# Adding the causal block mask by a one-row matmul instead of a memset of the scores

### What does this kernel compute?

```python
def mla_attention(q_nope, q_rope, k_nope, k_rope, v, mask):
    s = (jnp.einsum('bqhd,bkhd->bhqk', q_nope, k_nope)
         + jnp.einsum('bqhd,bkd->bhqk', q_rope, k_rope)).astype(jnp.float32) * MLA_SCALE
    if mask is not None:
        s = jnp.where(mask[None, None], s, NEG)
    p = jax.nn.softmax(s, axis=-1)
    return jnp.einsum('bhqk,bkhd->bqhd', p.astype(v.dtype), v)
...
        key_chunk = jnp.arange(T) // CHUNK

        def one_block(args):
            qn, qr, i = args
            q_chunk = (i * QBLOCK + jnp.arange(QBLOCK)) // CHUNK
            mask = key_chunk[None, :] <= q_chunk[:, None]
            return mla_attention(qn, qr, k_nope, kr_all, v_mla, mask)
```

### Which lines change?

The memset ahead of each row maximum of the prompt jobs is gone. In its place TensorE closes each job's sum of scores with one more matmul into the last 64 columns: its weights are one row of 128 (1 for the first 64 query rows, 0 for the others), its data one row of 64 times NEG, both bf16, so that NEG is added to the corner and 0 to the other rows. The constant that holds the masks grows from 256 to 448 columns, and the count of linked VectorE steps per layer falls from 227 to 195. The `stop` mark of a job's last bank moves to the new matmul.

```diff
--- before.py
+++ after.py
@@ -202,7 +202,7 @@
 SCALAR_STEPS = steps(SCALAR_ORDER, range(0, HEADS * NBLK, 2), [n for n in range(NUNITS) if COPIER[n] == 0])
 VECTOR_STEPS = steps(VECTOR_ORDER, range(1, HEADS * NBLK, 2), [n for n in range(NUNITS) if COPIER[n] == 1])
 N_STORES = 5
-DVE_STEPS, ACT_STEPS = 227, 57
+DVE_STEPS, ACT_STEPS = 195, 57
 
 
 class Signal:
@@ -322,7 +322,7 @@
     sink = sm("sink", [P, 2, HEADS])
     nsink = sm("nsink", [P, 2, HEADS])
     state = sm("state", [P, 2, 2 + 2 * NB])
-    masks = sm("masks", [8, 2 * P], BF16)
+    masks = sm("masks", [8, 3 * P + CH], BF16)
     edge = sm("edge", [P, 2 * CH], BF16)
     mean = sm("mean", [P, TILES])
     rstd = sm("rstd", [P, TILES])
@@ -347,7 +347,7 @@
     qst = [at(f"qst{i}", a, [P, 2, 2, P], F32R) for i, a in enumerate((SPL_AT + 13312, H_AT + 70656))]
     qr_lo = at("qr_lo", SPL_AT + 15360, [P, 2, P], F32R)
     masks_f = at("masks_f", ZT_AT, [8, masks.shape[1]])
-    own8, block_mask = masks[:, 0:P], masks[:, P:2 * P]
+    own8, block_mask, half_rows, band_mask = masks[:, 0:P], masks[:, P:2 * P], masks[:, 2 * P:3 * P], masks[:, 3 * P:]
 
     psum = nc.alloc_psum_tensor("psum", [P, 8, 512], F32)
     modw = [[at(f"modw{half}{i}", H_AT + 18432 * half + 36864 * i, [P, 4, 2, 512]) for i in range(2)] for half in range(2)]
@@ -1233,7 +1233,7 @@
                             half = HALVES[i % 2]
                             latent_queries(1)
                             pe.matmul(out[:, 0:w], qa[:, i, tile(t)], ckvT[:, 0:w], start=True, stop=False)
-                            mm = pe.matmul(out[:, 0:w], qr[half, i // 2, tile(t)], krT[half, 0:w], start=False, stop=True)
+                            pe.matmul(out[:, 0:w], qr[half, i // 2, tile(t)], krT[half, 0:w], start=False, stop=False)
                         elif i == 0:
                             pe.wait_ge(key_lo.sem, key_lo.at(lane.layer, 2))
                             pe.wait_ge(q_st.sem, q_st.at(lane.layer, t - SPLIT_FROM + 1))
@@ -1243,7 +1243,9 @@
                                                         (qa_lo[t % 2][:, i, :], ckv_hi),
                                                         (qst[t % 2][:, i % 2, i // 2, :], kr_hi),
                                                         (qst[t % 2][:, i % 2, i // 2, :], kr_lo))):
-                                mm = pe.matmul(out[:, a:b], q, k[:, a:b], start=(n == 0), stop=(n == 4))
+                                pe.matmul(out[:, a:b], q, k[:, a:b], start=(n == 0), stop=(n == 4 and b < w))
+                        mm = pe.matmul(out[:, w - CH:w], half_rows[0:1, :], band_mask[0:1, :],
+                                       start=False, stop=True)
                     else:
                         pe.wait_ge(mlc_in[t].sem, mlc_in[t].at(lane.layer, 16 * 3))
                         pe.wait_ge(qas_ok.sem, qas_ok.at(lane.layer, 2))
@@ -2019,9 +2021,6 @@
                 def maxima(j):
                     s = slot_of(j)
                     dve.wait_ge(score.sem, score.at(lane.layer, j + 1))
-                    if GROUP_OF[j]["kind"] == "mla_p":
-                        w = job_width(j)
-                        lane.link(dve.memset(s_view(j)[0:CH, w - CH:w], NEG))
                     lane.link(dve.tensor_reduce(smax[:, s, 0:1], s_view(j), AX.X, ALU.max))
                     ts(nmax[:, s, 0:1], smax[:, s, 0:1], -MLA_SCALE, None, ALU.mult, sig=negmax)
 
@@ -2200,11 +2199,14 @@
 
 def constants():
 
-    masks = np.zeros((NB, 2 * P), np.float32)
+    masks = np.zeros((NB, 3 * P + CH), np.float32)
     for b in range(NB):
         own = np.arange(P) // TS == b
         masks[b, 0:P] = own
         masks[b, P:2 * P] = np.where(own, 0, NEG)
+    masks[0, 2 * P:2 * P + CH] = 1
+    masks[1, 2 * P + CH:3 * P] = 1
+    masks[0, 3 * P:] = NEG
     pos = np.concatenate([np.arange(1024), np.tile(512 + np.arange(16), 8)]).astype(np.float32)
     rope = np.zeros((2, 128, 2, 1152), np.float32)
     for i, theta in enumerate((10000.0, 150000.0)):
```

### What did one profiled run look like?

One profiled execution on the slowest core, in us unless ns is written; L12 is line 12 of the kernel. 1 busy time (PEld: TensorE's weight loads), 2 busy tenths in 40 slices (PEclk: granted clock), 3 DMA queues, 4 the chain that ended last, 5 costly groups with the idle time before them and its releaser, 6 DMA issues.

```text
span 1227.1 us, 18020 instructions
## 1 busy us (share of the span) xinstructions
PE 1180.7 (96%) x7284; PEld 1040.7 (85%) x7284; DVE 617.2 (50%) x1076; ACT 431.1 (35%) x783; POOL 65.5 (5%) x51
## 2 busy tenths in 40 slices
PE   4699999999999999999999999999999999999996
PEld 4499999999995666789999999999998566769996
DVE  3753332335538866663285233234553886666143
ACT  5452321222227434451175223122223654445010
POOL 1100001000000000002130000100000000000211
PEclk9699999999999999999999999999999999999998
DMA  9912111112023543365121211111212242116012
GB/s 345 375 35 73 34 34 50 35 36 57 19 92 95 172 147 112 118 232 175 46 91 58 73 34 34 50 35 36 65 28 95 100 147 77 44 34 240 1 69 86
DMA packets 72062, 112.96 MB, mean 92 GB/s; under 512 B 3617, under 2 KB 55977, under 8 KB 70706
## 3 DMA queue, kind: packets, MB, share of 16 engines
q1 hardware_dynamic: 71986, 111.92, 26.9%
HBM read 94.43 MB, written 16.42 MB: 90 GB/s over the span
## 4 chain that ended last, share of the span: by engine, by line
PE 89%; DVE 6%; ACT 1%; DMA 1%; SPq 1%; issue 1%; DVEq 0%; POOLq 0%; POOL 0%; ACTq 0%
PE psum L911 55%; PE psum L1246 6%; PE psum L1299 5%; PE psum L1278 3%; PE psum L1199 3%; PE psum L1189 1%; PE psum L902 1%; DMA modw<-in_w_mod 1%; PE psum L1313 1%; PE psum L1236 1%; DVE w_lo L1843 1%; DVE h_lo L1793 1%; PE psum L1295 1%; PE psum L1235 1%; PE psum L1085 1%; PE psum L1253 1%
## 5 line engine op out<-in xcount | busy, mean ns | idle before, releaser
L911 PE MATMUL psum<-h_hi,w_hi 128*128 128x384 f32 x1392 | 473.8, 340 | 5.2 <-DVE ckvT L1845 2.5
L911 PE MATMUL psum<-h_hi,w_lo 128*128 128x384 f32 x1392 | 466.3, 335 | 0.0
L911 PE MATMUL psum<-h_lo,w_hi 128*128 128x384 f32 x1392 | 466.3, 335 | 0.0
L911 PEld LDWEIGHTS psum<-h_hi,w_hi 128*128 128x128 f32 x1392 | 262.2, 188 | 11.0 <-issue 7.8
L911 PEld LDWEIGHTS psum<-h_hi,w_lo 128*128 128x128 f32 x1392 | 262.4, 188 | 0.5 <-issue 0.5
L911 PEld LDWEIGHTS psum<-h_lo,w_hi 128*128 128x128 f32 x1392 | 262.2, 188 | 0.0
L1843 DVE TENSOR_TENSOR w_lo<-raw,w_hi 128x1024 fp32r<-128x1024 f32 x61 | 77.3, 1268 | 204.9 <-ACT w_hi L1450 204.1
L1450 ACT ACTIVATE w_hi<-raw 128x1024 fp32r<-128x1024 f32 (+1 forms) x62 | 65.3, 1053 | 258.2 <-PE psum L911 178.9
L1299 PE MATMUL psum<-pT,ckv 128*128 128x512 f32 x144 | 74.0, 598 | 1.6 <-DVE pT L1846 1.2
L1514 ACT ACTIVATE probs_p<-psum,nmax 128x128 f32<-128x128 f32 (+1 forms) x72 | 25.1, 361 | 121.3 <-DVE esink L1843 121.3
L748 POOL TENSOR_TENSOR sq_a<-sq_a,sq_a 128x768 f32<-128x768 f32 x12 | 22.1, 1842 | 764.1 <-ACT sq_a L1393 764.1
(11 more groups left out here) (226 smaller groups left out, 1443.2 us busy)
## 6 DMA issues: line engine op xcount, KB each, us to landing
raw<-in_w_in SPq DMA_DIRECT2D x18, 1024.0 KB, 5.4
raw<-in_w_mod SPq DMA_DIRECT2D x15, 1024.0 KB, 5.2
x<-xT_scratch SPq DMA_DIRECT2D x4, 2304.0 KB, 10.5
modw<-in_w_mod SPq DMA_DIRECT2D x8, 1024.0 KB, 15.0
raw<-in_w_out SPq DMA_DIRECT2D x10, 768.0 KB, 5.1
tab<-in_c_rope SPq DMA_DIRECT2D x6, 1152.0 KB, 6.8
tok<-in_x_prompt SPq DMA_DIRECT2D x2, 2048.0 KB, 10.1
ckvT_c<-in_cache_mla_ckvT SPq DMA_DIRECT2D x8, 512.0 KB, 3.6
```

The source lines that it names most:

```text
L911: mm = pe.matmul(psum[:, bank, 0:BLK], w_[:, k, :], h[:, k, blk(n)], start=(k == 0 and i == 0), stop=(k == KD - 1 and i == 2))
```

### What were the times without the change?

| | before |
|---|---|
| median of 3 runs | 1228.9 us (1226.93 to 1229.02) |
| profiled execution, its own time | 1229.02 us |
| its span | 1227.1 us |
| TensorE (PE) busy | 1180.7 us, 96% |
| weight loads (PEld) busy | 1040.7 us, 85% |
| VectorE (DVE) busy | 617.2 us, 50% |
| ScalarE (ACT) busy | 431.1 us, 35% |
| chain that ended last | PE 89%, DVE 6%, ACT 1%, DMA 1% |
| mean granted TensorE clock | 0.985 of full speed |

### What happened to the run time?

The edit cost 0.99% of the run time.

The changed kernel takes 1240.9 us against 1228.8 us, a ratio of 1.0099 (95% interval 1.0085 to 1.0114): slower by about 12.1 us, where about 6 us had been forecast.

A forecast was written before the change was run, and what follows sets the result against it. The prediction took TensorE to bound the attention stage of both layers. It summed 1228.9 + 6.7 (added matmuls) - 0.5 (VectorE) = 1235.1 us and expected 1235.0 us, with 8 chances in 10 for 1231.5 to 1238.5 us.

The forecast's parts named there:

- Where the limit lies: Attention of both layers: TensorE is the limit, busy 50.00 and 49.51 of 50 us, VectorE about 31 and 32.
- The price of one added pair: TensorE in attention: each one-row bf16 mask matmul with its load costs 0.105 us, 64 make 6.7 us (5.4 to 9.0).
- The load that has nothing to hide behind: TensorE, behind each mask: the full fp32 load has only the short 64-column matmul to hide behind; no size of its own.
- What VectorE gives back: Attention: 64 memsets, 7.2 us of VectorE time, go almost wholly off the path; 0.5 us given back.
- strongest rival: Attention: new pairs slip wholly under neighbouring matmuls, shorter VectorE chain removes TensorE waits; near 1227.5 us; no separate chance given.

### Why the prediction had the right direction and half the size

**The main cause.** The mask uses one row of the array and stands between matmuls of 128 or 64 rows. Each change of the height in use kept the next weight load from running ahead. In the changed kernel the 64 one-row matmuls added 13.5 us: 283 ns at each of 34 places between 128-row matmuls, about 130 ns at each of the 30 others. With the same mask spread over 128 rows, 127 of them zero, still in bf16, they added 3.4 us, and the kernel took 1231.4 us in place of 1240.9. The Trainium skill states the rule in "TensorEngine Tiling (Array Packing)", section Key Properties: "Changing tiling mode (not just tile) drains the TensorE". The traces agree if the height in use is taken as the mode: 283 against 80 ns at the 34 places, and behind 64-row scores 29 ns for a mask of 64 rows in the same half against 130 ns for one row.

**Where the limit lies: right.** The prediction said that TensorE sets the pace in the attention and that its added work is paid. TensorE stayed busy for 49.85 and 50.00 of 50 us in two stretches of it, and the 13.5 us at the places all but explain the result.

**The price of one added pair: the step that failed.** It was put at 0.105 us, between 0.085 us (two small bf16 pairs of the sample mask) and 0.14 us (a one-row mask in the local attention), 6.7 us in all, with 9.0 us as the highest. Measured were 0.211 us on average. Both rows gave the distance from the mask's own load to the load behind it, and for that part 0.14 was right: it is 0.13 us in the changed kernel. What was left out is the wait ahead of the mask's load. The trace of the kernel before had such a wait: the load path sat idle for 0.17 us, put down to "issue" (no wait that the profile shows), in front of the first of the two sample masks. At the 24 places behind 64-row scores it costs nothing more: the next matmul, of 128 rows, started 307 ns behind the score before the change, and the mask now starts 309 ns behind it; the mask only adds its own 130 ns. At the 34 places with 128 rows on both sides there was no such wait. There the next matmul started 171 ns behind the score, and the one-row mask starts 264 ns behind it (a 128-row mask 172 ns). So those places pay 93 ns ahead of the mask, 129 ns from the mask to the next matmul, and 61 ns more up to the one after that.

**The load that has nothing to hide behind: half right.** The prediction blamed the short matmul, only 64 columns long, for leaving the next fp32 load uncovered. A 128-row mask is just as short, and costs 80 ns at those 34 places in place of 283. What keeps the load from running ahead is mainly the change of height, not the 64 columns.

**What VectorE gives back: small, but about twice what was counted.** The prediction counted 0.5 us, for waits in the attention alone. Apart from the 64 places, TensorE's steps in the attention got shorter by 1.0 us; with the memset put back beside the matmul 0.6 us of that stayed, so about 0.4 us belongs to VectorE. Another 0.6 us was gained between the two attention stages, and went away with the memset put back. That one wasn't foreseen, and why memsets of the attention are felt there stays open. These are differences of single profiled executions; the time itself, 1240.5 us with the memset against 1240.9 us without, can't tell.

**The way to a faster kernel didn't open.** The prediction's strongest rival was a faster kernel, with mask matmuls that slip wholly under their neighbours and with the 1.6 us of waits gone (1227.3 us by that sum, where it wrote about 1227.5). Even the cheapest form tried, 128 rows in bf16, adds 3.4 us to TensorE, and that kernel is 0.25% slower than the one with the memset (interval 0.14% to 0.37%). The memset took 7.2 us of an engine that is busy half the time, and moving it onto the engine that sets the pace was a loss in all five forms measured.

**Type is not the cause, though it matters beside it.** A one-row mask in fp32r, the type of its neighbours, was slower still, 1247.1 us: its weight load takes 181 ns in place of 91, and a load that can't run ahead is paid in full. On the load the Trainium skill, "TensorE: Matmul & The Clock Gate", section "Weight-path perf modes — Fast Weight Load (FWL) and DoubleRow", says that fast weight load is on for 128 weights of a type other than FP32; 91 against 181 ns agrees if fp32r counts as FP32.

What stays open: why the places between two matmuls of 512 columns cost the most (328 to 341 ns), and where the 61 ns behind the next matmul come from. Not measured were masks of 32 rows, masks of 64 rows in the other half of the array than the score ahead of them, and masks that stand first in the sum. A change of width alone was not tried either; that it acts like one of height is read from the six places ahead of 32 weight columns, where the one-row mask cost 127 ns and the 128-row mask 43.

### What carries over to other kernels?

Price a small matmul from the load in front of it to the load behind it, in a place with the same neighbours, and read an "issue" gap in front of it as a part of its price, unless the gap was there without it. Before giving a filler matmul few rows, look at the height its neighbours use: padding it with zero rows to that height cost 80 ns here where one row cost 283. And moving work off an engine with slack onto the one that never idles needs a wait on that path that it ends; here that gave back about 1 us, against 13.5 us added.

### What did the runs show of the hardware?

- A bf16 matmul of one row and 64 columns between 128-row fp32 and fp32r matmuls delayed its successors by 283 ns on average; one of 128 rows, with the same columns and type, by 80 ns.
- Between a 64-row score and a 128-row matmul, in bf16, a 64-row mask in the score's half of the array added 29 ns, a 128-row mask 20 ns and a one-row mask 130 ns. The change of height between the two neighbours was there before: with the 64-row mask it comes behind the mask, with the 128-row mask ahead of it, and with the one-row mask there are two.
- Weight loads of 128 columns took 91 ns in bf16 and 181 ns in fp32r over a single row, and 96 and 187 ns over 128 rows. With 128 rows the type moved the 34 places, where loads run ahead, only from 80 to 86 ns, and the 24 places behind 64-row scores, where the mask's load can't, from 20 to 113 ns.
